# Delta rule on one Trainium2 core: the second direction's products cross partition halves in the inverse's growing steps

**Profile.** One profiled execution on the slowest core, in us unless ns is written; L12 is line 12 of the kernel. 1 busy time (PEld: TensorE's weight loads), 2 busy tenths in 40 slices (PEclk: granted clock), 3 DMA queues, 4 the chain that ended last, 5 costly groups with the idle time before them and its releaser, 6 DMA issues. The chain is left out here.

```text
span 2401.4 us, 38789 instructions
## 1 busy us (share of the span) xinstructions
PE 2221.6 (93%) x16370; PEld 1627.0 (68%) x16370; DVE 1328.2 (55%) x2540; ACT 547.7 (23%) x1217; POOL 243.8 (10%) x335
## 2 busy tenths in 40 slices
PE   5999989979997999999989999898887899999998
PEld 2557655558886855555558889544554588888998
DVE  2125855576661466666664542332675635778755
ACT  3103732422113321111110012111452032111110
POOL 2000100047750000000001000000210000000000
PEclk9999989989998999999999999999798899999999
DMA  9440002100004112122127777311000212333454
GB/s 338 141 158 19 1 18 53 36 2 4 4 4 141 36 44 62 53 57 66 53 81 243 248 227 210 118 44 44 14 1 18 70 36 71 88 88 88 123 170 147
DMA packets 223150, 205.07 MB, mean 85 GB/s; under 512 B 6579, under 2 KB 206978, under 8 KB 222786
## 3 DMA queue, kind: packets, MB, share of 16 engines
q1 hardware_dynamic: 209570, 157.06, 21.7%
q0 software_dynamic: 12416, 42.32, 5.2%
q10 hardware_dynamic: 992, 3.21, 0.4%
HBM read 200.48 MB, written 2.10 MB: 84 GB/s over the span
## 5 line engine op out<-in xcount | busy, mean ns | idle before, releaser
L1546 PE MATMUL banks<-mem 128*128 128x384 f32 (+1 forms) x2296 | 622.1, 433 | 0.0
L1546 PEld LDWEIGHTS banks<-mem 128*128 128x128 f32 x2296 | 434.2, 189 | 187.4
L2175 PE MATMUL banks<-mem 128*128 128x128 f32 x2464 | 287.0, 277 | 14.8 <-PEq L1818 7.7
L2175 PEld LDWEIGHTS banks<-mem 128*128 128x128 f32 x2464 | 279.7, 192 | 30.9 <-issue 26.1
L2363 PE MATMUL banks<-mem 128*128 128x512 f32 x400 | 190.6, 607 | 6.0 <-issue 6.0
L1486 PE MATMUL banks<-mem 128*128 128x256 f32 x640 | 144.8, 387 | 10.5 <-PEq L1377 8.4
L1740 DVE TENSOR_TENSOR mem<-mem,banks 128x384 f32<-128x384 f32 (+1 forms) x287 | 131.2, 487 | 41.4 <-PE banks L1546 38.7
L683 PE MATMUL banks<-mem 128*128 128x384 f32 x448 | 146.4, 485 | 2.1 <-PEq L429 1.4
L985 PE MATMUL banks<-mem 64*64 64x64 f32 x3840 | 127.9, 221 | 18.6 <-DVE mem L1261 11.4
L1486 PEld LDWEIGHTS banks<-mem 128*128 128x128 f32 x640 | 123.7, 194 | 29.9 <-issue 11.3
L985 PEld LDWEIGHTS banks<-mem 64*64 64x64 f32 x3840 | 120.4, 136 | 28.8 <-DVE mem L1261 13.7
(11 more groups left out here) (370 smaller groups left out, 2928.4 us busy)
## 6 DMA issues: line engine op xcount, KB each, us to landing
mem<-in_ffn_w_up SPq DMA_DIRECT2D x88, 512.0 KB, 4.6
mem<-in_w_mod POOLq DMA_DIRECT2D x48, 512.0 KB, 4.9
mem<-in_w_mod POOLq DMA_DIRECT2D x16, 1024.0 KB, 6.9
mem<-in_ffn_w_down SPq DMA_DIRECT2D x32, 512.0 KB, 4.8
mem<-in_ffn_w_down SPq DMA_DIRECT2D x16, 768.0 KB, 6.3
mem<-in_ffn_w_down SPq DMA_DIRECT2D x16, 704.0 KB, 7.8
mem<-in_ffn_w_down SPq DMA_DIRECT2D x16, 640.0 KB, 5.8
mem<-in_w_mod SPq DMA_DIRECT2D x8, 1024.0 KB, 12.1
```

The source lines that it names most:

```text
L1546: last = nc.tensor.matmul(fast.out(i, name), weights[:, k, :], tokens[:, k, :], start=k == 0, stop=k == 3)
L2175: last = c.nc.tensor.matmul(self.out(name), rows(k), weights[:, k - lo, :], start=k == 0, stop=k == 10)
```

**Starting point.**

| | us |
|---|---|
| median of 3 runs (lowest, highest) | 2400.19 (2397.09, 2405.35) |
| the profiled execution's own time | 2403.41 |
| span in the profile | 2401.4 |
| the level products (line 985): first start, last start | 516.9, 711.5 |
| TensorE busy in the span | 2221.6 |
| VectorE busy in the span | 1328.2 |

**Computes.**

```python
def gated_delta_chunked(q, k, v, g, beta, s0):
    ...
    decay = jnp.where(incl, jnp.exp(jnp.where(incl, diff, 0.0)), 0.0)
    kb = k * beta[..., None]
    a = jnp.where(strict, jnp.einsum('bhnid,bhnjd->bhnij', kb, k) * decay, 0.0)
    rhs = jnp.concatenate([v * beta[..., None], kb * jnp.exp(gc)[..., None]], axis=-1)
    sol = lax.linalg.triangular_solve(a, rhs, left_side=True, lower=True, unit_diagonal=True)
    ...
```

**Patch.** In the level products (lower part and correction) the second direction's matmul reads one half of the partitions and writes the other half, so that its results lie crossed after the lower part and straight again after the correction. For this the transposition writes the second direction's half of X crossed, in three instructions (128x256, 64x256, 64x256) in place of one of 128x512. All level products, square and cube too, write direction 0 to one PSUM bank and direction 1 to a second one, and the order of the 16 matmuls of a product becomes, per head pair: direction 0 upper, direction 0 lower, direction 1 upper, direction 1 lower. The reading instructions take the two banks' first 256 columns in place of one bank's 512.

```diff
-    GR, LEVEL, REC, OUT = 0, (1, 2), (3, 4), 5
+    GR, LEVEL, REC, OUT = 0, (slice(1, 3), slice(6, 8)), (3, 4), 5
...
-    both = [(pa, slice(64 * n, 64 * n + 64)) for n in range(8) for pa in halves]
+    quads = [(slice(64 * hh, 64 * hh + 64), slice(64 * (hh ^ cross), 64 * (hh ^ cross) + 64), u, slice(64 * p, 64 * p + 64))
+             for p in range(4) for u, hh, cross in ((0, 0, 0), (0, 1, 0), (1, 0, 1), (1, 1, 1))]
+    level = lambda i: c.ps[:, LEVEL[i], 0:256]
+    by_bank = lambda ap: ap.rearrange("p (u n) -> p u n", u=2)
...
-            def products(i, lhs, rhs):
-                for pa, fr in both:
-                    last = mm(c.ps[pa, LEVEL[i], fr], lhs[pa, fr], rhs[pa, fr], start=True, stop=True)
+            def products(i, lhs, rhs, cross):
+                for pa, other, u, fr in quads:
+                    to, cut = other if cross else pa, slice(256 * u + fr.start, 256 * u + fr.stop)
+                    last = mm(c.ps[to, LEVEL[i].start + u, fr], lhs[pa, cut], rhs[pa, cut], start=True, stop=True)
                 last.then_inc(level_ps[i], 1)
...
             def square(s):
                 pe.wait_ge(level_sb[s % 2], DVE_STEPS * (s // 2) + 1)
-                products(s % 2, m.X[s % 2], m.T[s % 2])
+                products(s % 2, m.X[s % 2], m.T[s % 2], False)
...
-                products(s % 2, m.D[s % 2], m.T[s % 2])
+                products(s % 2, m.D[s % 2], m.T[s % 2], False)
 
             def lower_part(s, n):
                 pe.wait_ge(level_sb[s % 2], DVE_STEPS * (s // 2) + 3 + 3 * n)
-                products(s % 2, m.A[s % 4], m.D[s % 2])
+                products(s % 2, m.A[s % 4], m.D[s % 2], True)
 
             def correction(s, n):
                 pe.wait_ge(level_sb[s % 2], DVE_STEPS * (s // 2) + 4 + 3 * n)
-                products(s % 2, m.X[s % 2], m.T[s % 2])
+                products(s % 2, m.X[s % 2], m.T[s % 2], True)
...
+            def turn_across(s):
+                to, one = m.X[s % 2], m.D[s % 2]
+                v.transpose(half(to, 0), half(one, 0))
+                for a, b in (halves, halves[::-1]):
+                    last = v.transpose(half(to, 1)[a], half(one, 1)[b])
+                last.then_inc(level_sb[s % 2], 1)
...
             def turn_inverse_of_four(s):
                 dve.wait_ge(of_four[s % 2], s // 2 + 1)
-                v.transpose(m.X[s % 2], m.D[s % 2]).then_inc(level_sb[s % 2], 1)
+                turn_across(s)
...
-                v.tensor_tensor(m.D[s % 2], m.D[s % 2], c.ps[:, LEVEL[s % 2], :], ALU.subtract).then_inc(level_sb[s % 2], 1)
+                v.tensor_tensor(by_bank(m.D[s % 2]), by_bank(m.D[s % 2]), level(s % 2), ALU.subtract).then_inc(level_sb[s % 2], 1)
```

More of the change, by code:

```diff
@@ L1113, in inverse_of_four @@
                 act.wait_ge(level_ps[s % 2], PE_STEPS * (s // 2) + 2)
-                f(m.D[s % 2], c.ps[:, LEVEL[s % 2], :], ACT.Copy).then_inc(of_four[s % 2], 1)
+                f(by_bank(m.D[s % 2]), level(s % 2), ACT.Copy).then_inc(of_four[s % 2], 1)
             def values(s):
@@ L1264, in with_square @@
                 dve.wait_ge(level_ps[s % 2], PE_STEPS * (s // 2) + 1)
-                v.tensor_tensor(eight(m.T[s % 2]), eight(c.ps[:, LEVEL[s % 2], :]), eye, ALU.add).then_inc(level_sb[s % 2], 1)
+                v.tensor_tensor(four(m.T[s % 2]), level(s % 2).rearrange("p u (v e) -> p u v e", v=4),
+                                eye.rearrange("p (u v) e -> p u v e", u=2), ALU.add).then_inc(level_sb[s % 2], 1)
+            def turn_across(s):
[4 more added lines that the diff above has]
+                last.then_inc(level_sb[s % 2], 1)
             def turn_inverse_of_four(s):
                 dve.wait_ge(of_four[s % 2], s // 2 + 1)
-                v.transpose(m.X[s % 2], m.D[s % 2]).then_inc(level_sb[s % 2], 1)
+                turn_across(s)
             def mask_level(s, n):
                 dve.wait_ge(level_ps[s % 2], PE_STEPS * (s // 2) + 3 + 2 * n)
-                v.tensor_tensor(four(m.T[s % 2]), four(c.ps[:, LEVEL[s % 2], :]), mask(1 + n),
+                v.tensor_tensor(four(m.T[s % 2]), level(s % 2).rearrange("p u (v e) -> p u v e", v=4), mask(1 + n),
                                 ALU.mult).then_inc(level_sb[s % 2], 1)
@@ L1295, in states @@
                     dve.wait_ge(out_ps, s)
-                by_bank = lambda ap: ap.rearrange("p (u n) -> p u n", u=2)
                 v.tensor_tensor(by_bank(m.S[(s + 1) % 2]), by_bank(m.kept), c.ps[:, REC[0]:REC[1] + 1, 0:256],
```

**Estimate beforehand.** The prediction took TensorE to set the pace of a full period, busy 30.04 of 32.5 us. Five periods at -1 us and +1 gave -4 us at best, about nothing with half overlap: 2398 us, between 2385 and 2413.

**Outcome.** The kernel now needs 0.83% more time.

The changed kernel is slower: 2419.43 us median against 2401.11, a ratio of 1.0083 with a 95% interval of 1.0059 to 1.0107, so 14 to 26 us. The range of the prediction ended at 2413.

What follows compares the result with a forecast made beforehand.

Steps and rivals of the forecast that it cites:

- four tiles would halve the 16 crossed products of a period: Level products on TensorE: 16 of a period's 20 fall from about 1.0 to 0.5 us, 8 us per period.
- wait for VectorE at nearly every level: Growing part of a period: TensorE waits for VectorE, so a period takes 23.5 us in place of 24.5.
- The size of the transposition: VectorE: three instructions of 0.37 us, about 1.1 in place of 0.71; 0.4 more each, 3.2 us over eight a period.
- The sum of -1 us a period and +1 in the first pair: Delta rule: five full periods gain 1 us each, the first pair loses about 1; -4 us at best.
- The strongest other way: Tiles stay two at a time, products 1.0 us, transposition waits about 2 us a period: 2411 us; slower had chance 0.30.

**Why the prediction was wrong.**

The main cause of the 18 us is the transposition in three parts on VectorE: from its start to the next instruction it takes 1.39 us, where the whole one took 0.64. Put into the kernel before by itself, as three straight parts (1.26 us) with nothing else changed, it cost as much as the whole change (ratio 1.0089 against 1.0083; the stage, from the first level product to the last, lasted 217.0 us against 217.5, from 194.7). With the transposition made whole again in the changed kernel, which leaves out the crossing of X (the transposed inverse) and so is no replacement for it, the kernel is faster than the one before (0.9956, interval 0.9935 to 0.9977).

A period below is one turn of the steady loop, from the first read of the state of one pair of steps to that of the next.

Point by point:

- That four tiles would halve the 16 crossed products of a period, from about 1.0 to 0.5 us each: right, nearly in full. A pair fell from 2.01 to 1.13 us. Two banks and the new order without the crossing changed nothing (ratio 0.9991). The Trainium skill, TensorEngine Tiling (Array Packing), Tiling Modes, counts four independent tiles of 64x64; the trace agrees, with 1.13 us where the products on two of them took 2.01.
- That TensorE, so relieved, would wait for VectorE at nearly every level: right. Its waits at the transposition ahead of the level products rose from 10.6 to 90.2 us (weight loads and matmuls summed).
- The size of the transposition: this is the step that failed. The prediction made it three instructions of 0.37 us, the step of a 256-wide subtraction, 1.1 us in all, and set that against the 0.71 us duration of the old one: 0.4 more. It should have compared step with step. The old one gave way to the next instruction after 0.64 us, and the three crossed parts take 1.39, each 0.46 with no overlap. So the term was 0.75 and not 0.4, or 6.0 us a period in place of 3.2. A part over 64 partitions costs as much as one over 128. As an estimate: with 0.75, and the added 2.8 us wholly on the path, the prediction's own sum turns from -1 to +1.8 us a period and from +1 to about +4 in the first pair of steps, +13 in all.
- The sum of -1 us a period and +1 in the first pair: the five measured periods are 35.6 to 39.2 us against 34.0 before (the last of them 32.9), and the first pair, which has no recurrence beside it, took 30.3 against 26.1: from one level's first mask to the next level's it was 5.2 us before and 6.3 to 6.8 after, where the prediction had 4.5 and 5. The periods gave 18.6 us and the first pair 4.2, together the 22.8 us of the stage, where the sum had 4 less. Even the period with the clock at 0.98 is 1.6 us longer, so the sign comes from VectorE without the clock.
- The strongest other way was named with the wrong cause: it wanted the tiles not to overlap. They overlapped, and it came out slower all the same, by more than the 2411 us that were given for it.
- The granted clock was not in the prediction: it put this term at nothing, without a reason. In the changed kernel the clock fell to 0.89 over the stage. Five periods at the 35.6 us of the least disturbed one would make 178 us, where they took 187.3 (546.39 to 733.68), so some 9 us of the 22.8, as an estimate, may hang on it; that is about what the sum with the right transposition still lacks. It was not isolated: the run that kept TensorE busy with doubled products had its clock at 0.98, but TensorE stood 65 us (weight loads and matmuls summed) in waits that the profile does not explain. It is not the main cause: the three-part transposition alone lengthened the stage by 22.3 us with the clock at 0.99.

What the faster products are worth depends on what VectorE does beside them: with one transposition of 128x512 they took about 10 us off the program (2384.5 against 2394.5), with three parts nothing (stage of 217.5 us with them, 217.0 without). Where the clock was at or near full speed, they were worth something in both: a period went from 34.0 to 31.4 us with the whole transposition, and from 37.4 to 35.6 with three parts (the last at a clock of 0.98). So the three parts cost 3.4 us a period beside the old products and 4.2 beside the fast ones, and what the changed kernel had won by 1.8 us in its least disturbed period it had lost again over five, which took 187.3 us against 186.3 with the old products and the three parts. The Trainium skill, TensorEngine Tiling (Array Packing), PSUM Bottleneck, says that tiling speeds up TensorE and not the emptying of PSUM, which may become the limit once TensorE is four times as fast. The trace agrees only in part: with products 1.8 times as fast TensorE does wait for VectorE, but the time went into the transposition between buffers outside PSUM and not into reading PSUM (the subtraction and the mask kept their 0.69 us).

**What to carry to other kernels.**

Before cutting an instruction in parts, read its cost from start to next start and look for one of the same operation with fewer partitions or columns: halving the partitions saved nothing here, and three parts took twice the time of one. When the engine that is relieved hands its work to another, the chain through both decides: 0.9 us saved on a pair of products was paid with 1.5 us on a pair of transpositions. Crossed products on four tiles are worth having where the layout that they need costs the other engine nothing: with the transposition whole they made the stage 9.8 us shorter. And an engine that is given gaps can lose clock: TensorE's fell to 0.89 over this stage, which no sum of durations taken at full clock contains.

**What the runs showed of the hardware.**

- 64x64 matmuls in float32 with 64 columns ran at 1.13 us for 64 records, 18 ns a record with its weight load, when they went to all four tiles in turn, and at about 31 ns on two.
- A float32 transposition on VectorE took 0.71 us for 128x512, 0.45 for 128x256, and 0.40 to 0.45 for 64x256. With parts that cross the partition halves, successive parts started 0.46 us apart; straight, the second started 0.37 us after the first, and the second and third together took 0.89 to the next instruction.
- In the changed kernel TensorE waited 90.2 us for the transposition of the inverse ahead of the level products (weight loads and matmuls summed), and its granted clock over the stage was 0.89; with the three-part transposition beside the old products it waited 42.2 us, and the clock was 0.99.
- With 8533 matmul records in 253.6 us in place of 5460 in 217.5, TensorE had 65.1 us of "issue" waits ahead of the level products (weight loads and matmuls summed; time in which it waited for nothing that the profile shows), where the changed kernel had 1.2. Their cause is open.
